# Key stage of a decoder layer: 128 token tiles turned by transposing DMAs instead of by TensorE

### What does this kernel compute?

```python
h = rms_norm(x, norm1_g[l]) * (1.0 + sc1) + sh1          # x: (1, 16384, 1024)
proj = h @ w_in
splits = list(np.cumsum([POOL_WIDTH, N_HEADS * HEAD_DIM] + [KV_WIDTH] * 6))
u, q, kc, vc, ksl, vsl, kw, vw, g = jnp.split(proj, splits, axis=-1)
k_cmp = rms_norm(compress_blocks(kv4(kc), *cmp_k), kc_gain)   # MLP over blocks of 32 tokens, stride 16
v_cmp = compress_blocks(kv4(vc), *cmp_v)
k_sel = rms_norm(kv4(ksl), ks_gain)
k_win = rms_norm(kv4(kw), kw_gain)
attn_out = nsa_attention(q, k_cmp, v_cmp, k_sel, kv4(vsl), k_win, kv4(vw), gates)
```

### What was edited?

`xn` of a tile is turned by one `dma_start_transpose` on SyncE's queue, straight from `xn` into `xT`. The TensorE transposes, the two PSUM banks they used and the copies on ScalarE and VectorE are gone. Three semaphores `d_t`, one for each `xn` buffer, say that a tile is turned; all who read `xT`, and ScalarE before it overwrites `xn`, wait for them. SyncE issues the turn of tile s-4 ahead of the load of tile s.

```diff
--- before.py
+++ after.py
@@ -382,14 +382,12 @@
     ckn = sb("ckn", [128, 2, 64], F32, st)
     cst = sb("cst", [128, 3, 2], F32, st)
     csq = sb("csq", [128, 2, 64], F32, st)
-    TB = [banks[j].bitcast(BF16) for j in range(2)]
-
     d_x, d_sv = [sem("kv_d_x%d" % j) for j in range(NX)], [sem("kv_d_sv0"), sem("kv_d_sv1")]
     d_kw, d_vw = [sem("kv_d_kw0"), sem("kv_d_kw1")], [sem("kv_d_vw0"), sem("kv_d_vw1")]
     d_w1, d_w2, d_ov = sem("kv_d_w1"), sem("kv_d_w2"), sem("kv_d_ov")
 
-    a_xs, a_xr, v_xr, v_xn, p_t = sem("kv_a_xs"), sem("kv_a_xr"), sem("kv_v_xr"), sem("kv_v_xn"), sem("kv_p_t")
-    a_e, v_e = sem("kv_a_e"), sem("kv_v_e")
+    a_xs, a_xr, v_xr, v_xn = sem("kv_a_xs"), sem("kv_a_xr"), sem("kv_v_xr"), sem("kv_v_xn")
+    d_t = [sem("kv_d_t%d" % j) for j in range(3)]
 
     p_p, a_ks, a_v, a_kr = sem("kv_p_p"), sem("kv_a_ks"), sem("kv_a_v"), sem("kv_a_kr")
     v_kss, v_krr, v_kn, p_kt, v_kt = sem("kv_v_kss"), sem("kv_v_krr"), sem("kv_v_kn"), sem("kv_p_kt"), sem("kv_v_kt")
@@ -420,22 +418,34 @@
     STEPS = NT + 5
 
 
+    def turned(e, s):
+
+        e.wait_ge(d_t[s % 3], 16 * (s // 3 + 1))
+
+    def sp_turn(e, s):
+        q, c0 = s // 4, (s % 4) * 128
+        e.wait_ge(v_xn, s + 1)
+        if q >= 2:
+            e.wait_ge(p_c, 2 * (q - 1))
+            e.wait_ge(p_p, 4 * (q - 1))
+            e.wait_ge(d_sv[q % 2], 16 * (q // 2))
+        e.dma_start_transpose(out=xT[q % 2][:, :, c0:c0 + 128], in_=xn[s % 3][:]).then_inc(d_t[s % 3], 16)
+
     def sp_save(e, s):
         q = s // 4
+        turned(e, s)
         if s % 8 == 0:
-            e.wait_ge(v_e, s // 2 + 1)
             e.dma_start(out=m.xt_scr[s // 8, :, :].rearrange("p (k t) -> p k t", k=8),
                         in_=xT[q % 2][:, :, (s % 4) * 128:(s % 4 + 1) * 128]).then_inc(d_sv[q % 2], 16)
         else:
-            e.wait_ge(a_e, (s + 1) // 2)
             i = ((s + 1) // 8) % NOWN
             e.dma_start(out=m.hx_scr[i // 4, :, :, i % 4, :], in_=xT[q % 2][:, :, 480:512]).then_inc(d_sv[q % 2], 16)
 
     def sp(e):
         for s in range(NT + 6):
+            if 0 <= s - NX < NT:
+                sp_turn(e, s - NX)
             if s < NT:
-                if s >= NX:
-                    e.wait_ge(v_xn, s - NX + 1)
                 e.dma_start(out=xs[s % NX], in_=m.xr[s * 128:(s + 1) * 128, :]).then_inc(d_x[s % NX], 16)
             if s == 4:
                 e.dma_start(out=B2c[:], in_=m.b2_d[:, :].broadcast_to([128, 128])).then_inc(d_ov, 16)
@@ -450,25 +460,10 @@
             e.wait_ge(d_sv[j], 16 * (NG // 2))
 
 
-    def pe_t(e, s):
-        e.wait_ge(v_xn, s + 1)
-        if s >= 2:
-
-            if s % 2:
-                e.wait_ge(a_e, (s - 1) // 2)
-            else:
-                e.wait_ge(v_e, s // 2)
-        for k in range(8):
-            mm = e.transpose(out=TB[s % 2][:, k * 128:(k + 1) * 128], in_=xn[s % 3][:, k * 128:(k + 1) * 128], identity=identb[:])
-        mm.then_inc(p_t, 1)
-
     def pe_p(e, s):
         q, c0 = s // 4, (s % 4) * 128
         n = 512 if window(s) else 256
-        if s % 2:
-            e.wait_ge(a_e, (s + 1) // 2)
-        else:
-            e.wait_ge(v_e, s // 2 + 1)
+        turned(e, s)
         if s >= 2:
             e.wait_ge(v_kn, s - 1)
         o = banks[4 + s % 2][:, 0:n]
@@ -487,8 +482,6 @@
         mm.then_inc(p_kt, 1)
 
     def pe_c(e, q):
-        e.wait_ge(a_e, 2 * q + 2)
-        e.wait_ge(v_e, 2 * q + 2)
         if q >= 1:
             e.wait_ge(a_c, q)
             e.wait_ge(v_cc, q)
@@ -542,11 +535,7 @@
             e.transpose(out=banks[3][:, 0:128], in_=ckn[:].rearrange("p g d -> p (g d)"), identity=ident[:]).then_inc(p_ckt, 1)
 
     def pe(e):
-        pe_t(e, 0)
-        pe_t(e, 1)
         for s in range(STEPS):
-            if s + 2 < NT:
-                pe_t(e, s + 2)
             if s < NT:
                 pe_p(e, s)
             if 0 <= s - 2 < NT:
@@ -569,20 +558,10 @@
         e.wait_ge(d_x[s % NX], 16 * (s // NX + 1))
         if s >= 3:
 
-            e.wait_ge(p_t, s - 2)
+            turned(e, s - 3)
         e.activation(out=xn[s % 3][:], in_=xs[s % NX], func=AF.Square, accum_out=xst[:, s % 4, 0:1]).then_inc(a_xs, 1)
         e.wait_ge(a_xs, s + 1)
         e.activation(out=xst[:, s % 4, 1:2], in_=xst[:, s % 4, 0:1], func=AF.Sqrt, scale=1.0 / D, bias=m.epsc[:, 0:1]).then_inc(a_xr, 1)
-
-    def e_waits(e, s):
-        q = s // 4
-        e.wait_ge(p_t, s + 1)
-        if q >= 2:
-            e.wait_ge(p_c, 2 * (q - 1))
-            e.wait_ge(d_sv[q % 2], 16 * (q // 2))
-
-    def e_dst(s):
-        return xT[(s // 4) % 2][:, :, (s % 4) * 128:(s % 4 + 1) * 128]
 
     def act_k(e, s):
         b, q, n = banks[4 + s % 2], s // 4, 2 if window(s) else 1
@@ -656,12 +635,9 @@
     def act(e):
         for s in range(4):
             act_x(e, s)
-        act_e(e, 1)
         for s in range(STEPS):
             if s + 4 < NT:
                 act_x(e, s + 4)
-            if s + 2 < NT and s % 2:
-                act_e(e, s + 2)
             if s < NT:
                 act_k(e, s)
             c = cmp_at(s)
@@ -670,20 +646,11 @@
             if s % 4 == 0 and 1 <= s // 4 <= NG:
                 act_c(e, s // 4 - 1)
 
-    def act_e(e, s):
-        e_waits(e, s)
-        e.activation(out=e_dst(s), in_=TB[s % 2].rearrange("p (k t) -> p k t", k=8), func=AF.Copy).then_inc(a_e, 1)
-
-
     def dve_x(e, s):
         e.wait_ge(a_xr, s + 1)
         e.reciprocal(out=xst[:, s % 4, 2:3], in_=xst[:, s % 4, 1:2]).then_inc(v_xr, 1)
         e.wait_ge(v_xr, s + 1)
         e.tensor_scalar(out=xn[s % 3][:], in0=xs[s % NX], scalar1=xst[:, s % 4, 2:3], scalar2=None, op0=ALU.mult).then_inc(v_xn, 1)
-
-    def dve_e(e, s):
-        e_waits(e, s)
-        e.tensor_copy(out=e_dst(s), in_=TB[s % 2].rearrange("p (k t) -> p k t", k=8)).then_inc(v_e, 1)
 
     def dve_k(e, s):
         b, n = banks[4 + s % 2], 2 if window(s) else 1
@@ -753,12 +720,9 @@
     def dve(e):
         for s in range(3):
             dve_x(e, s)
-        dve_e(e, 0)
         for s in range(STEPS):
             if s + 3 < NT:
                 dve_x(e, s + 3)
-            if s + 2 < NT and s % 2 == 0:
-                dve_e(e, s + 2)
             if s < NT:
                 dve_k(e, s)
             if s == 17:
```

### Where does the old version spend its time?

The page is one execution under the profiler, slowest core; times in us unless marked ns, Lnnn a source line. Parts: engine busy times, 40 slices in busy tenths (PEclk is TensorE's granted clock), DMA queues, the critical chain, the costliest instruction groups (busy, mean ns, idle before and its releaser), DMA issues. The chain is left out here.

```text
span 3086.3 us, 48679 instructions; the slowest of 8 cores (3073.0 to 3086.3 us)
## 1 busy us (share of the span) xinstructions
PE 2582.5 (84%) x14676; PEld 1189.1 (39%) x14676; DVE 1317.1 (43%) x2884; ACT 1767.3 (57%) x2563; POOL 170.8 (6%) x168
## 2 busy tenths in 40 slices
PE   6597778878488469999999999999898568999999
PEld 2254444444245223444434443444333234333333
DVE  1355454454376541313213222333344435666665
ACT  0465655555211159999999999999886313111111
POOL 0000000000110100000000000000000011112110
PEclk8688898888778689999999999999999789999999
DMA  5844444444367301101011000000000072212202
GB/s 151 173 126 109 117 106 111 111 108 109 93 191 219 88 3 26 24 4 26 1 24 23 3 22 22 20 18 18 20 16 22 15 197 78 52 42 68 45 12 110
DMA packets 149452, 210.29 MB, mean 68 GB/s; under 512 B 73330, under 2 KB 106610, under 8 KB 148883
## 3 DMA queue, kind: packets, MB, share of 16 engines
q1 hardware_dynamic: 131252, 164.02, 20.1%
q0 software_dynamic: 17952, 43.15, 6.0%
HBM read 194.34 MB, written 25.45 MB: 71 GB/s over the span
## 5 line engine op out<-in xcount | busy, mean ns | idle before, releaser
L1695 ACT ACTIVATE PT<-bk 128x1024 bf16<-128x1024 f32 x1168 | 1137.7, 1024 | 154.6 <-PE bk L1563 95.2
L1563 PE MATMUL bk<-MQ,KT 128*128 128x512 bf16 x2176 | 654.9, 381 | 24.9 <-DVE MQ L1788 16.1
L1582 PE MATMUL bk<-PT,Vsel 128*128 128x512 bf16 x2176 | 641.1, 378 | 11.0 <-DVE osb L1731 8.5
L1582 PEld LDWEIGHTS bk<-PT,Vsel 128*128 128x128 bf16 x2176 | 207.7, 97 | 281.7 <-issue 42.0
L1998 ACT ACTIVATE rst<-bk 128x512 f32<-128x512 f32 x128 | 76.3, 597 | 411.3 <-PE bk L1947 376.6
L1563 PEld LDWEIGHTS bk<-MQ,KT 128*128 128x128 bf16 x2176 | 163.2, 97 | 261.0 <-issue 211.0
L1962 PE MATMUL bk<-W2b,hid 128*128 128x512 bf16 x1024 | 241.5, 378 | 20.4 <-DVE x L2067 17.4
L1747 DVE TENSOR_SCALAR rsc<-bk 128x1 f32<-128x1 f32 x128 | 19.9, 156 | 543.0 <-PE bk L1605 543.0
L1947 PE MATMUL bk<-hT,W1b 128*128 128x512 bf16 x1024 | 225.5, 379 | 11.3 <-ACT rst L1998 7.5
L476 PE MATMUL bk<-Wkv,xT 128*128 128x512 bf16 (+1 forms) x1024 | 226.4, 370 | 0.0
L2067 DVE TENSOR_TENSOR x<-bk,x 128x512 f32<-128x512 f32 x256 | 176.4, 691 | 79.4 <-PE bk L1962 62.1
(11 more groups left out here) (214 smaller groups left out, 2953.9 us busy)
## 6 DMA issues: line engine op xcount, KB each, us to landing
Woutb<-xr SPq DMA_DIRECT2D x128, 512.0 KB, 4.3
wring<-w_ada POOLq DMA_DIRECT2D x16, 1024.0 KB, 8.3
w2st<-w_ff SPq DMA_DIRECT2D x32, 512.0 KB, 4.5
W1b<-w_ff POOLq DMA_DIRECT2D x8, 1024.0 KB, 9.0
x<-xr SPq DMA_DIRECT2D x16, 512.0 KB, 5.8
out<-x SPq DMA_DIRECT2D x16, 512.0 KB, 2.7
Woutb<-w_ada SPq DMA_DIRECT2D x2, 2048.0 KB, 15.7
wst<-w_ada SPq DMA_DIRECT2D x2, 2048.0 KB, 18.6
```

The costliest lines, as they stand in the source:

```text
L1563: mm = e.matmul(o, lhsT=lk, rhs=MQ[p][g][:, s_ // 16, :], start=True, stop=(mk is None))
L1582: mm = e.matmul(OB[g], lhsT=lv, rhs=PT[n % NPT][:, g * 512:(g + 1) * 512], start=(idx == 0), stop=(idx == nb - 1))
L1695: e.activation(out=PT[n % NPT][:], in_=SC[n % 2][:], func=AF.Exp).then_inc(a_e, 1)
```

### How fast was the old version?

| | |
|---|---|
| time, median of 3 runs | 3083.44 us (3082.98 to 3251.63) |
| the profiled execution's own time | 3087.4 us |
| span of the profiled core | 3086.3 us |
| TensorE busy, whole span | 2582.5 us (84%) |
| ScalarE busy, whole span | 1767.3 us (57%) |
| VectorE busy, whole span | 1317.1 us (43%) |
| key stage | from about 140 to about 840 us |
| TensorE / ScalarE / VectorE busy, 140 to 840 us | 538 / 389 / 340 us |
| granted TensorE clock, 140 to 840 us | 0.88 of full speed |
| mean busy share of the DMA engines, 140 to 840 us | 0.43, 110 GB/s |

### What was expected?

TensorE was taken to set the key stage's pace; of at most 0.84 us a tile (108 us) about 0.6 (75 us) would come back, with turns hidden, giving 3010 us, range 2960 to 3270.

### Did it help?

New time over old: 0.9872, so faster.

| | before | after |
|---|---|---|
| time, median | 3083.21 us (6 runs, 3080.53 to 3251.63) | 3049.93 us (6 runs, 3038.89 to 3159.38) |
| ratio after/before, 95% interval | | 0.9872, 0.9857 to 0.9888 |
| profiled execution, slowest core | 3086.3 us | 3041.4 us |
| key stage, median of 8 cores | 713 us | 669.5 us |

The account below looks back on a forecast made before the run.

Parts of the forecast that it names:

- TensorE sets the pace, and its 0.84 us a tile, 108 us in all, is an upper bound of which 0.6 us a tile comes back: Key stage: removing TensorE's transposes and the idle time before them saves at most 108 us over 128 tiles, 75 us expected.
- The copies are off the pacing engine and worth nothing: Key stage: of three things removed, only transposes counted; ScalarE's 45 evictions of 1019 ns and VectorE's 46 of 684 did not.
- A turn of about 5 us stays hidden: SyncE queue: a turn takes about 5 us, 7 behind a load; ScalarE wants the tile some 10 us after normalisation.
- The DMA engines come to about 80%: Key stage: adding a 256 KB transposing DMA per tile raises the queue's 41.4% fill of the DMA engines to about 80%.
- turns and loads pass one after the other, 6.9 us a tile, 3267 us: SyncE queue: turns and loads serialise, 128 tiles take 883 us, 183 us more; chance of slower by over 2% 0.36.

### Why was the prediction right in its direction, and where it failed?

All stage times here are those of the key stage, from ScalarE's first square to TensorE's last weight load for the multiplication of a single tile with `Wkv`, median of 8 cores of one profiled execution: 713 us before, 669.5 us after.

The main cause of the 39 us: the change took the turning of a tile out of the orders of three engines at once, and the larger part of the gain came from the copies on ScalarE and VectorE, not from TensorE. With eight unused transposes a tile and the old wait for the scaled tile s+2 put back on TensorE, the changed kernel still took only 0.9926 of the time before (0.9905 to 0.9947). So about 23 of the 39 us came with the copies gone, after paying for the turns; the other 16 came with TensorE's work and wait gone. That work was worth something only beside the missing copies: with the copies in place, cutting seven of eight transposes gave nothing. The stages agree: 713 to 687 us is 26 us for copies against turns, 687 to 681 us is 6 us for the wait, 681 to 669.5 us is 11 us for the transposes.

Turns by DMA are not free. Without any turn, its work or its waits, the stage took 649 us (one execution). Of these 64 us the changed kernel gives 20 back for the turns and for waiting on them, which leaves the 44 us seen. The table puts the runs side by side; clock and mean multiplication are those of one core of each.

| kernel | key stage, us | clock, 200 to 700 us | mean multiplication of a single tile with `Wkv`, ns |
|---|---|---|---|
| before | 713 | 0.89 | 365 |
| before, 7 of 8 transposes cut | 713 | 0.82 | 399 |
| before, ScalarE's copies cut to 16 columns | 702 | 0.90 | 363 |
| before, VectorE's copies cut to 16 columns (two cores) | 695 | 0.91 | 352 |
| before, copies of both cut (six cores) | 692 | 0.90 | 368 |
| before, transposes and copies both cut, waits kept | 684 | 0.86 | 385 |
| changed, no turns at all | 649 | 0.88 | 380 |
| changed, five `xn` buffers | 662 | 0.87 | 374 |
| changed | 669.5 | 0.86 | 380 |
| changed, transposes put back, their result unused | 681 | 0.91 | 361 |
| changed, the same and the wait for tile s+2 | 687 | 0.92 | 353 |

**"TensorE sets the pace, and its 0.84 us a tile, 108 us in all, is an upper bound of which 0.6 us a tile comes back": failed.** This is the step that missed. Being busiest, 77% of the stage, was taken for setting the pace. With seven of eight transposes cut and nothing else the kernel took 1.0014 of its time (1.0000 to 1.0029). With the copies cut already, the same cut took the stage from 692 to 684 us. Put back into the changed kernel, transposes that would fill 86 us of TensorE cost 11 us of stage, and with the wait 17, where the forecast gave TensorE all of its 75. The sum also left the clock out. With the transposes alone cut the granted clock fell from 0.89 to 0.82, so 40 us less of transposes in 500 came with 20 us more for the multiplications of single tiles, and TensorE's busy time fell by 6 us only (397 to 391): some of the busy time was elastic. The two levels of the clock can be read in the changed kernel's timeline, core 1, where eight 512-column multiplications take 3.57 us at the start of the stage, after 37 us of idle time, and 1.89 us at 139 us:

```profile
114.37 3.57 PE L471 MATMUL bk<-Wkv,xT 128*128 128x512 bf16 x8 [36.94 <-DMA xT<-xn]
...
139.42 1.89 PE L471 MATMUL bk<-Wkv,xT 128*128 128x512 bf16 x8
```

The Trainium skill, in "TensorE: Matmul & The Clock Gate", section "Part 1: The HAM clock gate", has it that "the default state is throttled, and activity releases the throttle"; the trace agrees in direction, with 0.89 before, 0.82 with transposes cut and 0.91 with them put back into the changed kernel. Whether the clock or the other engines held the pace once the transposes were cut was not separated.

**"The copies are off the pacing engine and worth nothing": failed.** With both copies cut to 16 columns and every transpose in place the kernel gained 21 us (ratio 0.9933, 0.9904 to 0.9962). Before the change ScalarE copied an odd tile in 1019 ns and VectorE an even one in 684 ns, each between the work on a tile's norm and on its keys. The two engines pass the key norm to and fro within every tile: over 91 tiles ScalarE waited 86.8 us for VectorE's sum and VectorE 57.4 us for ScalarE's root. The waits of the kernel before, core 5, 200 to 700 us:

```profile
ACT kst L607 <- DVE kst L694: 86.8, 90, 3.6
DVE kst L698 <- ACT kst L607: 57.4, 91, 1.2
...
ACT sq L592 <- PE bk L477: 47.3, 28, 4.1
```

A copy ahead of such an exchange delays it, although neither engine is over 60% busy. With both copies cut ScalarE's wait for the sum fell to 75.2 us over 93 tiles, while VectorE's for the root stayed, at 58.4 us. That the whole 21 us run through this exchange is argued and not shown.

**"A turn of about 5 us stays hidden": right in the duration, wrong in the slack.** It landed in 5.0 us. ScalarE was thought to want it some 10 us later, two mean steps. But steps are uneven, 2.5 us for tiles without window keys, and ScalarE waited 68 us in 35 waits between 200 and 700 us. The price of these waits was small: with five `xn` buffers they went, 24 us of waits for loads came in their place, and the stage gained 7.5 us, while the times could not be told apart (ratios 0.9868 and 0.9872). Another 13 us lie between that kernel and one with no turns; the forecast put both at nothing.

**"The DMA engines come to about 80%": right.** The mean share was 0.83. **The rival, "turns and loads pass one after the other, 6.9 us a tile, 3267 us": did not happen.** A tile took 5.05 us, and a load landed in 5.2 us for 4.3.

**The size.** 75 us were forecast and 39 measured, inside the range. That the right sign and a time inside the range came out is partly luck, as two errors ran against each other: TensorE's part was put at 75 us and measured 16 to 17, and the copies, put at nothing, brought 23 net of the turns. What remains open is how the last 35 us, from 684 us with both cuts to 649 us with no turn at all, divide over the kept eighth of the transposes, the kept short copies and the waits between engines.

### What carries over to other kernels?

A busy share near 80% does not make an engine the one that sets the pace; cut its suspect work alone and see whether the stage moves before counting that work as gain. Cut it again together with the next suspect: here the transposes were worth nothing beside the copies and 8 to 11 us without them. Where the granted clock is below 1, count the work removed together with what the rest will then take: here 40 us less per 500 came with 20 us more. Short work on two engines that hand results to each other within each tile can be worth more than longer work on the busiest, and the slack of a transfer must be taken from the shortest steps of the loop, not from their mean.

### What did the runs show of the hardware?

A transposing DMA of 256 KB from SBUF to SBUF added about 1,045 packets and 1.83 us of all 16 DMA engines, 143 GB/s. These are differences between the kernel with five buffers and the one without turns, so any slowing of the loads by the turns is counted in. In the kernel without turns loads and stores moved 57.0 MB in 43.1% of 500 us, 264 GB/s. In the changed kernel the issue of a turn held the SyncE queue for 1.24 us, that of a load for 0.56 us (medians). The Trainium skill, in "Advanced Engine Details and Errata", section "X-Bar Transpose (TRN2)", states that transposing DMAs are as fast as regular ones; in this kernel, where they share the engines with loads, they moved a byte at 0.54 of the rate, and the measurement decides.

TensorE's busy time between 200 and 700 us stayed within 386 and 408 us in the kernels whose windows are shown, whether it had 8, 1 or 0 transposes a tile, for the 90 to 99 tiles that passed, while the granted clock ranged from 0.82 to 0.91.
